# One weight sum of each set of the up projection by an adding DMA instead of VectorE

## What was changed

The sum for the product FOURTH (b21 with b11, 128 x 1024 elements) is no longer an instruction of VectorE. GpSimd issues a DMA that reads b11 and adds it onto b21 in `raw` (1024 pieces of 512 bytes), one for each set, once the sum SIXTH is made and the low part for the product SECOND is written. ScalarE waits for that DMA before it writes the high part for FOURTH. An adding DMA can't subtract, so the signs of the sums SEVENTH, SIXTH, FIFTH and of the activations' sums s3, s2, s4 are turned; the number and shapes of VectorE's other instructions stay.

```diff
-SUMS = {SEVENTH: 1, SIXTH: 2, FIFTH: 3, FOURTH: 4}
+SUMS = {SEVENTH: 1, SIXTH: 2, FIFTH: 3}
...
+    s_t4 = sem("up_weights_added_by_dma")
...
-        return FRONT_SUMS.index((s, pos)) + 1 if in_front(it, s) else it * 16 + (4 * s + SUMS[pos])
+        return FRONT_SUMS.index((s, pos)) + 1 if in_front(it, s) else it * 12 + (3 * s + SUMS[pos])
...
             if pos in SUMS:
                 act.wait_ge(up_sum, sum_due(it, s, pos))
+            if pos == FOURTH:
+                act.wait_ge(s_t4, it * 64 + 16 * (s + 1))
             act.activation(ring_hi[i % 4], up_weights(s, pos), ACT.Copy).then_inc(up_hi, 1)
...
+        for j in range(UP_SETS):
+
+            it, s = divmod(j, 4)
+            pool.wait_ge(up_sum, sum_due(it, s, SIXTH))
+            pool.wait_ge(up_lo, it * 28 + (turn(it, s, SECOND) + 1))
+            pool.dma_start(up_block((N_E + s) % 2, 1, 0), up_block((N_E + s) % 2, 0, 0), accum_op=ALU.add)\
+                .then_inc(s_t4, 16)
...
-                dve.tensor_tensor(s3[:, m], z2[:, m, 0], z2[:, m, 1], ALU.subtract).then_inc(s_s3, 1)
+                dve.tensor_tensor(s3[:, m], z2[:, m, 1], z2[:, m, 0], ALU.subtract).then_inc(s_s3, 1)
...
-                dve.tensor_tensor(z2[:, k, 0], z2[:, k, 1], z2[:, k, 0], ALU.subtract).then_inc(s_s12, 1)
+                dve.tensor_tensor(z2[:, k, 0], z2[:, k, 0], z2[:, k, 1], ALU.subtract).then_inc(s_s12, 1)
...
-                ins = dve.tensor_tensor(b12, b22, b12, ALU.subtract)
+                ins = dve.tensor_tensor(b12, b12, b22, ALU.subtract)
             elif pos == SIXTH:
...
-                ins = dve.tensor_tensor(b11, b12, b11, ALU.add)
-            elif pos == FIFTH:
+                ins = dve.tensor_tensor(b11, b12, b11, ALU.subtract)
+            else:
...
-                ins = dve.tensor_tensor(b12, b22, b11, ALU.subtract)
-            else:
-                dve.wait_ge(up_lo, it * 28 + (turn(it, s, SECOND) + 1))
-                ins = dve.tensor_tensor(b21, b21, b11, ALU.subtract)
+                ins = dve.tensor_tensor(b12, b22, b11, ALU.add)
...
-            dve.tensor_tensor(z2[:, KH:KD, 0], z2[:, KH:KD, 0], z2[:, 0:KH, 0], ALU.subtract).then_inc(s_s12, 1)
+            dve.tensor_tensor(z2[:, KH:KD, 0], z2[:, KH:KD, 0], z2[:, 0:KH, 0], ALU.add).then_inc(s_s12, 1)
```

## What the kernel has to compute

```python
D_MODEL = 2048
D_FF = 4 * D_MODEL

def merge_and_ffn(h, ..., norm_ffn_g, w_up, w_down):
    ...
    h = h + jnp.einsum('btd,de->bte', merged, w_out)
    z = rms_norm(h, norm_ffn_g)
    a = jnp.square(jax.nn.relu(jnp.einsum('btd,df->btf', z, w_up)))
    return h + jnp.einsum('btf,fd->btd', a, w_down)
```

## Baseline

| what | before |
| --- | --- |
| median of 3 runs | 2870.47 us (2868.2 to 2873.42) |
| span of the profiled execution | 2870.6 us |
| busy over the whole span: TensorE, VectorE, ScalarE, GpSimd | 2799.1, 1409.6, 903.6, 859.6 us |
| up projection, 1440 to 2090 us: idle time of TensorE by what it waited for, from 1440 to 1560 us | 3.8 us for VectorE's low part of an activation sum (s4l), 2.7 us for low parts of weights, 2.4 and 1.2 us for sums out of PSUM |
| the same, from 1560 to 2090 us | none |
| granted TensorE clock, 1440 to 1500 us and 1500 to 2090 us | 0.94 and 1.00 of full speed |
| each load of a set of `w_up`, 2048 KB, from issue to landing | 9.2 us (median, 1560 to 2090 us) |

### Its profile

How to read it: one execution, slowest core, us unless ns; L and a number is a source line. 1 busy time by engine, 2 the same in 40 slices (tenths; PEclk the granted TensorE clock), 3 DMA queues, 4 the chain that set the end, 5 groups by cost and what they waited for, 6 DMA issues and landing times.

```text
span 2870.6 us, 52925 instructions
## 1 busy us (share of the span) xinstructions
PE 2799.1 (98%) x22714; PEld 2728.3 (95%) x22714; DVE 1409.6 (49%) x2130; ACT 903.6 (31%) x1152; POOL 859.6 (30%) x280
## 2 busy tenths in 40 slices
PE   6999999999999999999989999999989999999998
PEld 6998999999999889999989999999989999999998
DVE  4666764653738023322277777777752222223222
ACT  4133223233222133323243434444332222222223
POOL 2443432332336423333300000000034444444441
PEclk9999999999999999999999999999999999999999
DMA  6233332322348434444424343443463233332321
GB/s 191 81 104 98 129 104 71 103 71 78 101 139 295 156 121 133 133 127 132 130 78 140 120 146 123 136 134 124 140 222 119 89 118 118 120 135 99 119 89 60
DMA packets 268621, 353.70 MB, mean 123 GB/s; under 512 B 9706, under 2 KB 199362, under 8 KB 267241
## 3 DMA queue, kind: packets, MB, share of 16 engines
q1 hardware_dynamic: 231955, 294.97, 31.0%
q10 hardware_dynamic: 29262, 30.28, 3.2%
q0 software_dynamic: 7200, 25.30, 2.6%
HBM read 309.51 MB, written 41.19 MB: 122 GB/s over the span
## 4 chain that ended last, share of the span: by engine, by line
PE 84%; issue 6%; DVE 4%; POOL 2%; ACT 2%; DMA 1%; DVEq 1%; ACTq 0%; POOLq 0%
PE PP L1933 55%; PE PP L2305 17%; PE AB L2305 3%; PE PP L1960 3%; POOL lo L1186 2%; PE AB L1945 1%; PE AB L2193 1%; PE AB L2139 1%; PE AB L2130 1%; DVE prod L1603 1%; DMA qb<-q_scratch 1%; PE AB L2021 0%; DVE lo L1702 0%; DVE craw L1827 0%; ACT AB L795 0%
## 5 line engine op out<-in xcount | busy, mean ns | idle before, releaser
L1186 POOL TENSOR_TENSOR lo<-raw,hi 128x2048 fp32r<-128x2048 f32 x168 | 799.0, 4756 | 1886.1 <-ACT hi L774 1210.1
L774 ACT ACTIVATE hi<-raw 128x2048 fp32r<-128x2048 f32 x168 | 321.3, 1913 | 612.1 <-PE PP L1933 594.0
L1933 PE MATMUL PP<-zh,hi 128*128 128x260 f32 x2080 | 439.1, 292 | 2.0 <-DVE dheld L1398 1.1
L1933 PE MATMUL PP<-fh,hi 128*128 128x260 f32 x2048 | 413.9, 283 | 7.3 <-issue 4.9
L1933 PE MATMUL PP<-zh,lo 128*128 128x260 f32 x2080 | 419.8, 283 | 0.0
L1933 PE MATMUL PP<-zl,hi 128*128 128x260 f32 x2080 | 419.5, 283 | 0.0
L1933 PE MATMUL PP<-fh,lo 128*128 128x260 f32 x2048 | 413.2, 284 | 0.0
L1933 PE MATMUL PP<-fl,hi 128*128 128x260 f32 x2048 | 412.5, 283 | 0.0
L1702 DVE TENSOR_TENSOR lo<-raw,hi 128x1024 fp32r<-128x1024 f32 x224 | 274.0, 1225 | 156.2 <-ACT hi L1042 154.9
L1933 PEld LDWEIGHTS PP<-zh,hi 128*128 128x128 f32 x2080 | 321.1, 189 | 20.6 <-issue 17.1
L1042 ACT ACTIVATE hi<-raw 128x1024 fp32r<-128x1024 f32 x224 | 236.7, 1060 | 280.8 <-DVE raw L1719 79.2
(11 more groups left out here) (429 smaller groups left out, 5309.0 us busy)
## 6 DMA issues: line engine op xcount, KB each, us to landing
raw<-in_w_in_dram SPq DMA_DIRECT2D x36, 2048.0 KB, 8.3
raw<-in_w_up_dram SPq DMA_DIRECT2D x32, 2048.0 KB, 9.4
raw<-in_w_down_dram SPq DMA_DIRECT2D x32, 2048.0 KB, 8.1
ffn_scratch<-stg SPq DMA_DIRECT2D x32, 520.0 KB, 2.8
craw<-ffn_scratch SPq DMA_DIRECT2D x16, 1040.0 KB, 6.3
raw<-in_w_out_dram SPq DMA_DIRECT2D x8, 2048.0 KB, 9.7
gates_scratch<-gst ACTq DMA_DIRECT2D x32, 260.0 KB, 3.3
raw<-in_w_attn_out_dram SPq DMA_DIRECT2D x8, 1024.0 KB, 5.4
```

The lines of the kernel that those rows point to most:

```text
L774: act.activation(part(hi, kind, u), raw_unit(kind, u), ACT.Copy).then_inc(hi_done, 1)
L1186: pool.tensor_tensor(part(lo, kind, u), raw_unit(kind, u), part(hi, kind, u).bitcast(F32), ALU.subtract)\
L1933: mm = pe.matmul(PP[:, slot, f, 0:HC], w[:, k, P * e:P * e + P], a[:, f, :], start=(k == 0 and n == 0), stop=(k == nk - 1 and n == 2))
```

## Measured

New time over old: 1.0031, so close to no change.

The changed kernel took 2878.06 us (median of 8 runs, 2876.82 to 2882.79) beside 2869.82 us for the kernel before (8 runs, 2868.14 to 2873.95): a ratio of 1.0031, with a 95% interval of 1.0020 to 1.0041. It is slower by 8.2 us; the interval is 5.7 to 11.8 us (0.0020 and 0.0041 of 2870). The profiled execution has a span of 2875.9 us.

What follows compares the result with a forecast made beforehand. TensorE alone was taken to bound the steady sets, so the VectorE time removed (some 39 us) returns nothing and the transfer costs nothing; the front moves within 0.2% either way. Forecast 2871 us, range 2866 to 2890.

Steps and rivals of the forecast that it cites:

- the steady sets would cost nothing: Steady sets: TensorE busy all 200 of 200 us, VectorE 149.48; transfer of 7 to 12 us fits the 14 us slack.
- a landing within 8.6 us would shift nothing: Steady sets: transfer can start at 1617.94 us, old sum ended at 1626.58, so landing within 8.6 us shifts nothing.
- one within 14 us would be absorbed: Steady sets: TensorE needs FOURTH's high part at about 1634.4 us, another 5.5 us of slack, 14 us in all.
- estimated at 7 to 12 us: Adding transfer: Pool's queue took 7.6 us for 512 KB; 64 pieces per engine at 166 ns take 10.6 us.
- 3 to 4 us for a 12 us transfer: Second set: landing after 8.6 us is even, 7 us gives back about 1 us, 12 us loses 3 to 4.
- only the front could move: Only in the front does TensorE wait for VectorE, so only there can time change, within 0.2% either way.
- The way to the slow side that was named: Some 31 sets: 16 us transfers stall TensorE 2 us each, time about 2932 us; chance of any slower result 0.28.

## Review

### Why the prediction was right and where it was wrong

The main cause: in two of the 32 sets the adding DMA shares the DMA engines with another large transfer and lands 11.3 to 11.6 us after its issue instead of 6.9, and just there VectorE, which waits for it by way of ScalarE, is what TensorE waits for: in the second set its longest wait grew from 2.4 to 5.8 us. With the fourth sum given back to VectorE in these two sets alone, and left with the DMA in the other 30, the kernel took 2869.39 us, a ratio of 0.9999 to the kernel before, in place of 1.0031. With the competing load held back in the second set the transfer landed there after 6.4 us; for the last set, where it runs beside a reload of the down projection's operands, the company is read from the trace and was not varied.

- That the steady sets would cost nothing because TensorE alone bounds them was right. 28 sets took 560.20 us before and 560.08 after; the 1.2 us of VectorE saved in each set were worth nothing there.
- That a landing within 8.6 us would shift nothing and one within 14 us would be absorbed there was put to the test only at its near end. From the fourth set to the last but one the transfer landed 6.5 to 8.7 us after its issue. In five of these sets, four of them with landings of 8.4 to 8.7 us, ScalarE waited 0.2 to 0.75 us for it, and TensorE waited for nothing. Between 8.7 and 14 us no run shows a steady set.
- The transfer was estimated at 7 to 12 us, from a price of 166 ns a packet on Pool's queue, where packets had 3.5 KB in the mean (25.30 MB over 7200) and here have 512 bytes. It took 6.4 us alone, 6.9 in the median, and 11.3 to 11.9 us beside another large transfer, at 64 to 73 ns a packet, so the price per packet was more than twice too high. The range of the duration held, but by luck of its width: the forecast took one duration for all sets, and what else was in flight made two. The kernel before had the rows for that: SyncE issued its load at 1472.48 us there, just before the second set's transfer could start at 1475.07, and in the steady sets at 1608.97, 9 us before the place of the transfer.
- The loss in the second set was forecast as 3 to 4 us for a 12 us transfer. That was right: with 11.6 us the sum that TensorE waits for came 3.4 us later. By the trace 4.3 us were lost; the other 0.9 are the product behind the wait, which ran at a lower granted clock and of which the forecast knew nothing.
- The step that failed was that only the front could move. VectorE also sets the time at the end of the up projection, where the first operands of the down projection stand behind the last set's low part in its order. There 2.8 us were lost by the trace; with the second set put back alone, the kernel still took 2873.51 us, a ratio of 1.0017 (1.0008 to 1.0027). The forecast allowed 0.2% either way for one place; with two the loss is 0.31%. So the stated range (2866 to 2890 us) held the time, but the forecast of 2871 us was 7 us low: it took the front as even, and the second place was not in it at all.
- The way to the slow side that was named, a transfer of 16 us that stalls every set, some 62 us in all, did not happen.

What stays open: the traces account for 6.95 us of the 8.2 us between the medians. The rest is within the interval, and the last microseconds of the kernel, where nothing was changed, differ from profile to profile without an order (from the last copy of the sums of squares to the last output row of VectorE it is 10.70 us before, 13.08 after, and 10.74 to 11.75 in the four other kernels). How the loss divides between the two places is open by some us: in the kernel with only the second set put back, the granted clock fell at other moments than in the others, and the trace gives 1.54 us less than before in the front and 4.61 more at the end.

### What to carry to other kernels

Taking work off an engine that is not the limit gains nothing where it has slack, and putting a transfer's landing in its place adds a deadline that must hold in every set, the first and the last too. A DMA's duration belongs to its moment: look up, for each place where it will run, what the other queues carry then, above all at the ends of a stage, where the loads do not follow the steady rhythm. An engine that works in order hands a late input on to all that stands behind it, and at a stage's end that is the next stage.

### What the runs showed of the hardware that was not expected

An adding DMA inside SBUF of 512 KB in 1024 pieces of 512 bytes took 6.4 us from issue to landing when it was alone and 6.9 us in the median of all sets; Pool's own instruction is 1.5 us, and the transfer moved about 145 GB/s while only its packets ran (1622 to 1624 us of the changed kernel). The Trainium skill gives for a DMA on Pool's queue, in "DMA: Bandwidth & Descriptors", section "Anatomy of one DMA — SWDGE (gpsimd) path", 2.0 us and one more for each 436 KB; an estimate by that page would be 3.2 us. The adding one took twice that. No run here has the same copy without the addition beside it, so it is not shown that the addition is what costs; the plain 512 KB transfers on this queue in an earlier stage took 7.6 us in the median.

A wait of TensorE can cost more than its length. Where TensorE had stood idle for 5.8 us after the change, the granted clock was 0.50 of full speed from 1488 to 1492 us, the lower of its two levels, 1.2 GHz, and the product after the wait took 5.54 us. A steady one takes 2.87. Before the change, with a wait of 2.4 us, the clock was 0.84 in that window and 0.74 in the next, and the product took 4.64 us; the difference is 0.9 us of the 4.3 lost in the second set. A wait is not always followed by the lower clock: with the fourth sum of the second set alone put back on VectorE, TensorE waited 2.4 us at the same place, the granted clock stayed at 1.00, and the product took 3.11 us. That is 1.5 us between two waits of one length. The product before the change, then the one with the second set put back, with its window (stretch, length, busy us and number of instructions of TensorE, of its weight loads, of VectorE, ScalarE and GpSimd, granted clock, DMA share, GB/s):

```profile
1489.60 4.64 PE AB L2305 x24
```

```profile
1487.06 3.11 PE AB L2322 x24
```

```profile
1486.00:1490.00 4.00, 2.94 (x24) 2.97 (x25) 3.59 (x7) 2.01 (x2) 0.00 (x0) 1.00 0.98 281
```

Windows of the kernel after (the same columns):

```profile
1485.00:1488.00 3.00, 0.00 (x0) 0.00 (x0) 3.00 (x5) 0.00 (x0) 0.00 (x0) 0.92 0.48 130
1488.00:1492.00 4.00, 3.10 (x14) 3.13 (x15) 3.58 (x6) 2.00 (x2) 0.00 (x0) 0.50 0.98 290
1492.00:1496.00 4.00, 4.00 (x27) 4.00 (x26) 1.83 (x3) 1.06 (x1) 1.53 (x1) 0.71 0.58 158
1496.00:1500.00 4.00, 4.00 (x33) 3.88 (x32) 2.80 (x3) 1.45 (x2) 0.00 (x0) 1.00 1.27 211
```

After the change the clock fell while TensorE was idle (0.92 from 1485 to 1488 us), stayed low over the first matmuls after the wait, and was back at full speed by 1496 us.
